# Row loads released by weight blocks, an earlier weight section, and unread matmuls in two waits of TensorE, at the start of an encoder layer

### Which function is being tuned?

```python
mod = jax.nn.silu(c) @ w_ada + b_ada                    # (B, 3D)
shift, scale, gate = jnp.split(mod, 3, axis=-1)
h = rmsnorm(x, norm_g) * (1.0 + scale[:, None, :]) + shift[:, None, :]
z = h @ w_in                                            # (B, S, IN_WIDTH)
a, ga, u, v, gb, ma, mb = jnp.split(z, IN_SPLITS, axis=-1)
y_a = fourier_branch(a, w_fmix, b_fmix) * jax.nn.silu(ga)
y_b = sgu_branch(u, v, sgu_ln_g, sgu_ln_b, w_s, b_s) * jax.nn.silu(gb)
merged = jax.nn.sigmoid(ma) * (y_a @ w_pa) + jax.nn.sigmoid(mb) * (y_b @ w_pb)
out = merged @ w_out
return x + gate[:, None, :] * out                       # then a final rmsnorm
```

### What was edited?

Four edits, all in the first 70 us.

- The first four row blocks are no longer loaded at once. SyncE loads the small tables first, and then row block i when `w_ada` block i has landed.
- Row blocks 4 to 7 are loaded when `w_ada` block 6 has landed, in place of block 7.
- GpSimd loads section 0 of `w_in` when `w_ada` block 5 has landed, in place of block 6.
- TensorE gets `keep_busy(n)`: n matmuls of 128 columns into a PSUM bank of which nothing is read. 48 stand behind the transposes of the modulation row, 56 in the first quarter, between the first `stage1` and the transposes of row blocks 4 to 7.

```diff
+        def keep_busy(n):
+
+            p = bank("idle", n)
+            held[(turn[0] - 1) % 8] = None
+            for i in range(n):
+                pe.matmul(p[:, 0:128], lhsT=identb_sb, rhs=F_sb, start=True, stop=True)
+
...
         def a_quarter(rd, f, q):
             for j in range(4):
                 if j == 2:
+                    if rd == "A1" and q == 0:
+                        keep_busy(56)
                     a_transposes(rd, q + 1)
                 a_proj(rd, f, 4 * q + j)
                 if 4 * q + j:
...
         ins.then_inc(*up("mt"))
+        keep_busy(48)
...
-        pool.wait_ge(*at("wa6"))
+        pool.wait_ge(*at("wa5"))
         section(0)
...
         sp.dma_start(out=identb_sb, in_=identb.ap()).then_inc(*up("tab", "first", by=16))
-        a_loads("A1", 4)
         for dst, src in ((badaT_sb[:], b_adaT), (ngT_sb[:], norm_gT), (id3_sb[:], ident3), (F_sb, Fm)):
             sp.dma_start(out=dst, in_=src.ap()).then_inc(*up("tab", by=16))
-        sp.wait_ge(*at("wa7"))
+        for i in range(4):
+            sp.wait_ge(*at("wa%d" % i))
+            a_loads("A1", i + 1)
+        sp.wait_ge(*at("wa6"))
         a_loads("A1", 8)
```

### What did one profiled run look like?

How to read it: one execution, slowest core, us unless ns; L and a number is a source line. 1 busy time by engine, 2 the same in 40 slices (tenths; PEclk the granted TensorE clock), 3 DMA queues, 4 the chain that set the end, 5 groups by cost and what they waited for, 6 DMA issues and landing times.

```text
span 1236.4 us, 19334 instructions; the slowest of 8 cores (1228.8 to 1236.4 us)
## 1 busy us (share of the span) xinstructions
PE 1198.7 (97%) x6128; PEld 563.5 (46%) x6128; DVE 718.0 (58%) x1147; ACT 473.6 (38%) x820; POOL 301.5 (24%) x393
## 2 busy tenths in 40 slices
PE   5799999999999999999999999999999999999997
PEld 1254544444444455555444444444444444444443
DVE  0384586556566678858655546545567554455544
ACT  1384332323314377845333243234243323332322
POOL 0131122721221233201612202212217113122111
PEclk9899999999999999999999999999999999999999
DMA  9999895234554468756412402413254415034121
GB/s 280 255 269 182 197 171 164 69 120 137 166 159 153 153 224 259 239 169 152 95 76 77 129 34 79 127 51 103 86 122 125 112 68 138 39 98 104 52 86 69
DMA packets 91264, 166.57 MB, mean 135 GB/s; under 512 B 39834, under 2 KB 52506, under 8 KB 90014
## 3 DMA queue, kind: packets, MB, share of 16 engines
q1 hardware_dynamic: 80750, 138.98, 36.4%
q0 software_dynamic: 9120, 17.96, 9.5%
q10 hardware_dynamic: 1296, 8.40, 2.0%
HBM read 143.41 MB, written 31.47 MB: 141 GB/s over the span
## 4 chain that ended last, share of the span: by engine, by line
PE 89%; DMA 4%; DVE 3%; issue 2%; ACT 1%; POOL 1%; ACTq 0%; SPq 0%; DVEq 0%; POOLq 0%
PE ps L498 43%; PE ps L587 13%; PE ps L523 7%; PE ps L487 7%; PE ps L513 7%; PE ps L452 6%; DMA arena<-w_ada 3%; PE ps L431 2%; DMA arena<-xA 1%; DVE arena L1135 1%; PE ps L459 1%; PE ps L547 1%; PE ps L574 1%; DVE arena L1130 1%; PE ps L534 1%
## 5 line engine op out<-in xcount | busy, mean ns | idle before, releaser
L498 PE MATMUL ps<-arena 128*128 128x512 bf16 x2688 | 602.3, 380 | 0.7 <-DVE arena L1105 0.4
L498 PEld LDWEIGHTS ps<-arena 128*128 128x128 bf16 x2688 | 262.1, 98 | 313.9 <-issue 4.9
L1467 POOL TENSOR_TENSOR arena<-arena 128x512 bf16<-128x512 bf16 x84 | 117.4, 1397 | 279.2 <-DVE arena L1153 279.2
L587 PE MATMUL ps<-arena 128*128 128x512 bf16 x768 | 171.1, 379 | 0.0
L1150 DVE TENSOR_TENSOR arena<-ps,arena 128x512 bf16<-128x512 f32 x96 | 66.2, 690 | 174.2 <-PE ps L513 174.2
L869 ACT ACTIVATE arena<-arena 128x1024 bf16<-128x1024 f32 x47 | 49.7, 1057 | 212.6 <-DVE arena L1177 212.5
L1426 POOL TENSOR_TENSOR stat<-stat,eps_sb 128x1 f32<-128x1 f32 (+1 forms) x113 | 29.3, 259 | 392.4 <-ACT arena L869 288.5
L587 PEld LDWEIGHTS ps<-arena 128*128 128x128 bf16 x768 | 75.0, 98 | 90.5 <-issue 0.8
L845 ACT ACTIVATE arena<-ps 128x512 bf16<-128x512 f32 x96 | 57.1, 595 | 153.6 <-PE ps L498 140.8
L513 PE MATMUL ps<-arena 128*128 128x512 bf16 x384 | 99.4, 381 | 4.0 <-DVE arena L1135 2.7
L523 PE MATMUL ps<-arena 128*128 128x512 bf16 x384 | 99.3, 381 | 0.7 <-DVE arena L1112 0.7
(11 more groups left out here) (93 smaller groups left out, 1088.7 us busy)
## 6 DMA issues: line engine op xcount, KB each, us to landing
arena<-xB SPq DMA_DIRECT2D x96, 512.0 KB, 5.1
arena<-xA SPq DMA_DIRECT2D x48, 512.0 KB, 6.4
yu<-arena SPq DMA_DIRECT2D x47, 512.0 KB, 2.9
arena<-w_ada SPq DMA_DIRECT2D x24, 512.0 KB, 5.4
arena<-w_in POOLq DMA_DIRECT2D x9, 1024.0 KB, 16.3
arena<-w_ada ACTq DMA_DIRECT2D x8, 1024.0 KB, 23.7
Gd<-arena SPq DMA_DIRECT2D x48, 128.0 KB, 4.9
arena<-Gd SPq DMA_DIRECT2D x12, 512.0 KB, 8.4
```

What stands on the lines that cost most here:

```text
L498: ins = pe.matmul(p[:], lhsT=w_in_sb[:, sec, kc, c * 128:(c + 1) * 128], rhs=hT[:, kc, :], start=(kc == 0), stop=(kc == 7))
L587: ins = pe.matmul(p[:], lhsT=mg(T)[:, d, j * 128:(j + 1) * 128], rhs=w_out_sb[:, d, half * 512:(half + 1) * 512], start=(d == 0), stop=(d ...
L1467: pool.tensor_tensor(out=m, in0=m, in1=sig(d, 1), op=ALU.add).then_inc(*up("mg_pool", T, d))
```

### What were the times without the change?

| what | value |
|---|---|
| time, median of 3 runs | 1239.23 us (1236.27 to 1426.92) |
| profiled execution, its own time | 1237.97 us |
| its span on the slowest core (core 5) | 1236.4 us |
| spans of the eight cores | 1228.8 to 1236.4 us |
| PE (TensorE matmul) busy | 1198.7 us, 97% of the span |
| DVE (VectorE) busy | 718.0 us, 58% |
| ACT (ScalarE) busy | 473.6 us, 38% |
| POOL (GpSimd) busy | 301.5 us, 24% |
| chain that ended last: PE, DMA, DVE | 89%, 4%, 3% of the span |

### What was predicted before the run?

TensorE was taken to bound the kernel from about 64 us on; -1.8 + 3.4 - 1.5 - 0.4 = -0.3 us, or about +2 us if the clock falls, gave no change, 1237.5 us, range 1233 to 1242 us.

### Faster or slower?

About level: a run takes 0.23% more time than it did.

The changed kernel takes 1241.0 us (median; 1239.71 to 1241.95), the kernel before 1237.5 us in the same comparison. The ratio, which counts fast runs alone and leaves out those like the 1426.92 us of the kernel before, is 1.0023, with a 95% interval of [1.0013, 1.0033]: some 2.9 us slower. That is within 2%, but well clear of the noise. The profiled execution took 1239.9 us; its slowest core (core 2) spans 1238.4 us.

What follows compares the result with a forecast made beforehand.

Steps and rivals of the forecast that it cites:

- TensorE bounds all but the start: Whole kernel: TensorE bounds it from about 64 us on; the change moves only when that unbroken stretch begins and what precedes it.
- The earlier loads move the first position transform by 1.8 us: Start of the kernel: shorter ScalarE waits for row blocks bring the first stage1 from 59.8 to about 58 us.
- The 56 matmuls cost 3.4 us at full clock: Behind VectorE's copy, on TensorE's path: the 56 unread products cost 3.4 to 6.0 us, depending on the clock.
- the sum: Start of the kernel: -1.8 + 3.4 - 1.5 - 0.4 = -0.3 us if the clock stays up.
- The clock that stays up: TensorE around the wait for VectorE's copy: the clock stays up, for a total of -0.3 us.
- its fall in the wait: TensorE in the wait for VectorE's copy: the clock falls again, for a total of about +2 us.
- The 48 matmuls behind the modulation row: Ahead of the first projections: they fill idle time and make these quicker than 6.32 us, which then wait for the same copy.
- The 56 give back 1.9 us: Behind the 56: a warm clock takes the 32 transposes from 3.42 to 1.96 us; the next projection gains 0.2 to 0.4 us.
- The strongest way to the other side: Start of the kernel: last w_ada blocks pushed back 4 us and the 56 at the lower clock, giving about 1243 us.
- The rival: Loads at the start: the moved loads cost the time by the new DMA hole, 2 to 3 us slower; no chance given.

### Why was the prediction wrong?

The prediction was no change, 1237.5 us, with 1241.0 us still inside its range; measured was a slowdown of 0.23%, 2.9 us. Cause: the 56 unread matmuls stand on TensorE's path, behind the wait for VectorE's copy instead of in it. They hold up the transposes of the next row blocks by 5.03 us in the mean of the cores, and only 0.94 us of that comes back behind them. With the 56 left out the kernel took 0.9999 of the time before; with the 56 moved to the head of that wait, where they fill idle time, 0.9991; with both groups of unread matmuls put into the kernel before and its loads left as they were, 1.0044.

- **TensorE bounds all but the start, and only the start of its unbroken stretch can move.** Right in the main. The first product with `w_pa`, near 173 us, starts 2.89 us later in the mean of the cores, and the mean span of the cores is 3.25 us longer.
- **The earlier loads move the first position transform by 1.8 us.** Right in size, in part by luck: it moved from 58.98 us to 57.30 us in the mean, 1.68 us sooner, and by +0.4 to -3.8 us in single cores. The prediction took the gain from ScalarE's shorter waits alone and saw none in `w_ada`, whose last block indeed landed no sooner. But its first blocks did, so that TensorE was done with the modulation row 0.92 us sooner; only the other 0.76 us lie behind it. Of the DMA hole that was filled (the lowest slice near 38 us rose from 8 to 109 GB/s in the eight cores to 159 to 206 GB/s) little reaches TensorE, as predicted, because ScalarE has to square four row blocks behind the modulated rows. The moved loads alone made the kernel about 1.0 us faster (0.9992, at the edge of its interval).
- **The 56 matmuls cost 3.4 us at full clock, or up to 6.0 us at the lower one; the sum took 3.4.** Here the sum failed. The right price was near the other end: they hold up the transposes by 5.03 us in the mean, and themselves took 4.63 to 5.54 us in the eight cores; in core 2, with 5.36 us, the granted clock was 0.50 from 56 to 62 us and then rose. The same 56 took 3.29 us in every core when they stood at the head of the wait, at a granted clock of 1.00. The Trainium skill, "TensorE: Matmul & The Clock Gate", section "Wait — 56ns, not 53.3ns?", gives 55.6 ns for a matmul of 128 columns at full clock and 106.7 ns at half; as an estimate from that page, 56 of them are 3.1 us and 6.0 us. The trace agrees: 3.29 us at full clock, and between the two where the clock rose on the way.
- **The clock that stays up was the main case; its fall in the wait, at about +2 us, the other one.** The same failure seen from its cause: the other case came, and nearly at its price. The 48 matmuls behind the modulation row did what was said: the first projections took 3.4 to 3.6 us in all eight cores, against 5.2 to 6.5 us before. But the result is needed no sooner, so what they save becomes waiting: 4.64 us behind the projections, against 2.69 us before. The granted clock was 1.00 during the projections of all eight cores and fell to 0.50 behind them: in six cores before the wait of 4.64 us was over, in cores 3 and 4 within the first us behind it. The prediction noted that the projections would wait, and did not follow the longer wait to the clock. With the 48 but without the 56, the stretch from the first position transform to the last transposes of the round (near 95 us) was 37.58 us; with neither, 35.99 us. In the times these two overlap (0.9999 and 0.9992), so the 48's own loss is shown by the profiles alone. The length of the wait does not decide by itself: in the kernel before, the three cores with a lower clock behind it had waited 1.92 to 2.17 us, the five others 2.75 to 3.44 us.
- **The 56 give back 1.9 us: 1.5 us of the transposes and 0.4 us of the next projection.** Against the kernel before, too much: 0.94 us, of which only about 0.6 us by the clock. The term was read from the slowest core, where the transposes took 3.42 us. In five of the eight cores they took 1.95 us already, at a granted clock of 1.00, and there was nothing to win. Against the changed kernel without the 56, the 56 do give back 1.93 us, but most of that is what the 48 had lost.
- **Left out of the sum:** between 95 and 173 us TensorE waits longer, 0.47 us in the mean of the cores, in the changed kernel for rows read back from memory and for a small table. With the moved loads alone this part is 0.66 us longer. It is small, and not the cause.
- **The strongest way to the other side: `w_ada` pushed back by 4 us, and the 56 at the lower clock.** The first did not come, the second largely did.

Put right, the sum is -1.68 + 5.03 - 0.94 + 0.47 = +2.88 us. It is 3.2 us above the predicted -0.3 us: 1.6 us by the price of the 56, 1.0 us by what they give back, 0.5 us by the term left out and 0.1 us by the first position transform.

The rival, that the moved loads cost by the DMA hole that now stands at 66 to 71 us, is ruled out. The loads alone were not slower, and the hole comes with the 56 matmuls where they stand in the change, which keep VectorE waiting for 4.07 us: in the eight cores the lowest slice from 66 us on is 0 to 87 GB/s in the changed kernel and 0 to 133 GB/s with the unread matmuls and the old loads, but 172 GB/s or more with the moved loads alone and 211 GB/s or more with the 56 in the wait.

What stays open: whether the change without its unread matmuls beats the kernel before by 1 us for certain, and whether unread matmuls at the best place found add anything to it (0.9991 against 0.9992). The intervals of both better variants reach 1.0000. Open is also what makes the clock fall behind the wait in some cores and not in others.

### What carries over to other kernels?

Where unread matmuls stand decides what they cost: in the same kernel 56 of them cost 5.0 us behind a wait and nothing that shows at the head of it, where they took 3.29 us of 4.64 us. That they must be shorter than the wait follows from this, but no run tried longer ones. Even there they bought no time that can be told from the moved loads alone. A step that is made quicker ahead of a fixed arrival only lengthens the next wait, and what the clock does there is part of the price. And before a term is taken from the slowest core, the other cores should be looked at for the same rows: here five of eight had no low clock to win back.

### What was unexpected of the hardware?

The granted clock may answer too late for the work that raised it. In core 5 of the kernel before, TensorE ran its first projections from 51.33 us for 6.32 us with hardly a pause; the row of 51 to 57 us shows nearly the lower level throughout (0.51). In the next 3 us, with 0.83 us of work, the grant was 1.00, and when the transposes came behind that wait it was down again at 0.54. Columns: busy time of PE, PEld (its weight loads), DVE, ACT and POOL, granted clock, DMA share, GB/s.

```profile
51.00:57.00 6.00, 5.67 (x14) 2.05 (x15) 1.42 (x2) 3.85 (x8) 1.33 (x4) 0.51 1.01 316
57.00:60.00 3.00, 0.83 (x4) 0.19 (x2) 2.02 (x3) 1.96 (x4) 0.71 (x3) 1.00 1.03 352
60.00:63.00 3.00, 3.00 (x31) 2.98 (x31) 2.27 (x4) 2.67 (x5) 0.81 (x2) 0.54 0.98 352
```

In cores 3 and 4 of the changed kernel it was still 1.00 from 56 to 57 us, without a matmul, and fell only when the first position transform and the 56 matmuls were running (0.97 and 0.64 from 57 to 58 us, 0.50 from 58 to 60 us).

The cores of one execution differ in this, with the same program: in the kernel before, five of eight had the clock up for the transposes and three had not. That alone is worth 1.6 us in the stretch from the first position transform to the last transposes of the round (35.55 us in cores 0 and 7, 37.18 us or more in cores 4, 5 and 6).
